# Low parts of 32 weight blocks from a negated copy and an accumulating DMA, in a two-layer network kernel

## The edit

For the blocks that `added` names, ScalarE writes a second copy of each piece, scaled by -1 and rounded, into `wlo`, and counts `neg_done`. GpSimd waits for that and issues a DMA that reads the block again from HBM and adds it to `wlo`; VectorE does nothing for them. The buffer of the raw block is free for the next load at `neg_done`. These are the plain blocks after the first output block, without down blocks 2 to 11 of each layer. In layer 1, the small rows that ScalarE's queue stored to HBM are stored from GpSimd's queue. Some semaphores are merged for it, and the spill and the later reload of x are put between the new DMAs in GpSimd's program. Core of the diff:

```diff
+        def added(w):
+            return w > W_OUT[0] and not strassen(w) and not (S[w_k[w]][0] == "down" and 2 <= S[w_k[w]][2] < 12)
+
+        OPS_LO = [0]
+        for w in range(nw):
+            OPS_LO.append(OPS_LO[-1] + (0 if added(w) else len(ring(w))))
+        ADDED = [sum(added(v) for v in range(w + 1)) for w in range(nw)]
+        ADDED_IN = [sum(added(v) and v % 2 == w % 2 for v in range(w + 1)) for w in range(nw)]
+
+        def low_ready(eng, w, i=None):
+
+            if added(w):
+                eng.wait_ge(low_in[w % 2], 16 * ADDED_IN[w])
+            else:
+                eng.wait_ge(lo_done, lin(OPS_LO[w + 1], PER_LO, i))
...
                 elif j >= 0:
-                    sp.wait_ge(lo_done, lin(OPS[w_ord[j] + 1], PER, i))
+                    if added(w_ord[j]):
+                        sp.wait_ge(neg_done, ADDED[w_ord[j]])
+                    else:
+                        sp.wait_ge(lo_done, lin(OPS_LO[w_ord[j] + 1], PER_LO, i))
...
+            def add_low(w, i=None):
+
+                pool.wait_ge(neg_done, ADDED[w])
+                src = block_source(w_k[w], i)
+                pool.dma_start(wlo[:, w % 2, :].rearrange("p (k n) -> p k n", n=src.shape[2]), src, accum_op=ALU.add) \
+                    .then_inc(low_in[w % 2], 16)
...
+            def store_rows(m):
+
+                pool.wait_ge(mod_row, m + 1)
+                for c in range(2):
+                    pool.dma_start(stored_at(m)[:, c], modrow[c:128:32, m % 2, :]).then_inc(tail_st[m % 2], 16)
...
+                if added(W_OUT[0] + j):
+                    add_low(W_OUT[0] + j)
...
+                    if t == 3 and i < 3:
+                        for w in range(2):
+                            first = (W_UP[0], W_IN1, W_UP[1])[i] + w
+                            if added(first):
+                                add_low(first)
...
+                if added(W_UP[layer] + 2):
+                    add_low(W_UP[layer] + 2)
+                for t in range(LAT):
+                    spill_x(layer, t)
+                for kind, n, i in mlp_steps(pool):
+                    w = w_ord[S.index((kind, layer, n))]
+                    if added(w + 1):
+                        add_low(w + 1, i)
+                    if (kind, n) == ("up", 2):
+                        spill_x(layer, LAT)
+                    if (kind, n) == ("down", 12):
+                        fetch_x_again(layer)
+                if added(w_ord[S.index(("down", layer, 15))]):
+                    add_low(w_ord[S.index(("down", layer, 15))])
...
+            add_low(W_IN1 + 2)
             for g in range(2, 4):
                 pool.wait_ge(pl_f, 2 * (g - 1))
                 pool.dma_start(ic[:, g % 2, :], A["t_icnt"][g].partition_broadcast(P)).then_inc(ic_ld[g % 2], 16)
-            pool.wait_ge(mod_tr, GATE_SUM[1])
-            load_gate_rows(2, 0)
-            pool.wait_ge(gate_rows_ld, 16 * 3)
+                add_low(W_IN1 + g + 1)
+            for m in range(M_TAIL, 48):
+                if m == 46:
+                    pool.wait_ge(mod_tr, GATE_SUM[1])
+                    load_gate_rows(2, 0)
+                    add_low(W_OUT[1])
+                store_rows(m)
+            add_low(W_OUT[1] + 1)
+            pool.wait_ge(sum_rows_ld, 16 * 6)
             load_gate_rows(3, 1)
             spread_gate(2)
+            add_low(W_OUT[1] + 2)
+            add_low(W_OUT[1] + 3)
...
             def first_units(i, w, half0, half1):
...
                     if f % 2 == 0:
-                        pe.wait_ge(lo_done, OPS[w + f // 2 + 1])
+                        low_ready(pe, w + f // 2)
...
                     act.activation(ring_piece(whi, w, g), piece(w, g), ACT.Copy).then_inc(hi_done, 1)
+                    if added(w):
+                        ins = act.activation(ring_piece(wlo, w, g), piece(w, g), ACT.Copy, scale=-1.0)
+                        if g == len(ring(w)) - 1:
+                            ins.then_inc(neg_done, 1)
...
-                tail_store(KT + f)
...
             def split_lo(w, i=None, ops=None):
 
+                if added(w):
+                    return
```

More of the change, by code:

```diff
@@ L277, in build @@
         raw_ld = [sem(f"raw_ld{n}") for n in range(RING0)]
-        hi_done, lo_done = sem("hi_done"), sem("lo_done")
+        hi_done, lo_done, neg_done = sem("hi_done"), sem("lo_done"), sem("neg_done")
+        low_in = [sem("low_in0"), sem("low_in1")]
         mod_main, mod_row, mod_tr, mod_out = sem("mod_main"), sem("mod_row"), sem("mod_tr"), sem("mod_out")
@@ L281, in build @@
         row_st = [sem("row_store0"), sem("row_store1")]
-        gate_rows_ld, vec_rows_ld = sem("gate_rows_ld"), sem("vec_rows_ld")
+        sum_rows_ld = sem("sum_rows_ld")
+        tail_st = [sem("tail_store0"), sem("tail_store1")]
         gate_cp, gate_out = sem("gate_cp"), sem("gate_out")
         gate_in = [sem("gate_ffn_in"), sem("gate_mix_in")]
-        ld_head, ld_vec, ld_lam, ld_small, ld_mix = (sem(n) for n in
-            ("ld_head", "ld_vec", "ld_lam", "ld_small", "ld_mix"))
+        ld_vec, ld_small, ld_mix = (sem(n) for n in
+            ("ld_vec", "ld_small", "ld_mix"))
         x_ld = [sem(f"x_ld{t}") for t in range(NT)]
@@ L293, in build @@
             ("xb_mm", "xb_ev", "cv_v", "cv_th", "cv_ok"))
-        ld_dt, ld_kc, ld_st, v_ev, mask_ok = (sem(n) for n in
-            ("ld_dt", "ld_kc", "ld_state", "v_ev", "mask_ok"))
+        ld_lam_dt, ld_kc, ld_st, v_ev, mask_ok = (sem(n) for n in
+            ("ld_lam_dt", "ld_kc", "ld_state", "v_ev", "mask_ok"))
         dt_w, dt_wl, dt_row, dt_cp, dt_mm, dt_v, dt_ok = (sem(n) for n in
@@ L462, in build, with block_source @@
         PER = 4 * len(PIECES) + 4 * 2
+        PER_LO = PER
+        def added(w):
[10 more added lines that the diff above has]
+                eng.wait_ge(lo_done, lin(OPS_LO[w + 1], PER_LO, i))
+        def block_source(k, i=None):
+            kind, layer, n = S[k]
+            if kind == "up":
+                c0 = n * BW if i is None else bass.ds(i * (4 * BW) + n * BW, BW)
+                src = A[f"w_up_l{layer}"][:, slice(c0, c0 + BW) if i is None else c0]
+            elif kind == "down":
+                r0 = (n // 2) * CHUNK
+                rows = slice(r0, r0 + CHUNK) if i is None else bass.ds(i * (2 * CHUNK) + r0, CHUNK)
+                src = A[f"w_down_l{layer}"][rows, (n % 2) * 512:(n % 2) * 512 + 512]
+            elif kind == "out":
+                src = A[f"w_out_l{layer}"][(n % 2) * 512:(n % 2) * 512 + 512, (n // 2) * 512:(n // 2) * 512 + 512]
+            elif kind == "pool":
+                src = A["pool_w_l1"].rearrange("g k n -> (g k) n")
+            elif kind == "mod":
+                src = A[f"w_mod_l{layer}"][:, n * BW:(n + 1) * BW]
+            else:
+                src = A[f"w_{kind}_l{layer}"][:, n:n + BW]
+            return src.rearrange("(k p) n -> p k n", p=P)
         def at_ring(buf, its, cols=None):
@@ L500, in rows_stored @@
             for n in range(2):
-                eng.wait_ge(row_st[n], 32 * ((m - M_MIX) // 2))
+                if m > M_TAIL:
+                    eng.wait_ge(tail_st[n], 32 * ((m - M_TAIL) // 2))
+                else:
+                    eng.wait_ge(row_st[n], 32 * ((m - M_MIX) // 2))
         def tail_bank(m):
@@ L530, in load @@
                 elif j >= 0:
-                    sp.wait_ge(lo_done, lin(OPS[w_ord[j] + 1], PER, i))
[L532 to L548, removed]
+                    if added(w_ord[j]):
+                        sp.wait_ge(neg_done, ADDED[w_ord[j]])
+                    else:
+                        sp.wait_ge(lo_done, lin(OPS_LO[w_ord[j] + 1], PER_LO, i))
+                src = block_source(k, i)
                 sp.dma_start(raw_block(k).rearrange("p (k n) -> p k n", n=src.shape[2]), src) \
                     .then_inc(raw_ld[raw_slot(k)], 16)
-            sp.dma_start(head[:], A["t_head"]).then_inc(ld_head, 16)
+            sp.dma_start(head[:], A["t_head"]).then_inc(ld_vec, 16)
             sp.dma_start(vec_rows[0:8, 0, :], A["c"].rearrange("a (k p) -> (a k) p", p=P)).then_inc(ld_vec, 16)
@@ L586, in _ @@
             for n, name in enumerate(("lam_q1_l0", "lam_k1_l0", "lam_q2_l0", "lam_k2_l0")):
-                pool.dma_start(lamv[:, n, :], A[name].partition_broadcast(P)).then_inc(ld_lam, 16)
+                pool.dma_start(lamv[:, n, :], A[name].partition_broadcast(P)).then_inc(ld_lam_dt, 16)
             steps = [0]
@@ L603, in _ @@
             pool.wait_ge(mod_main, M_MIX)
[L604 to L608, removed]
+            pool.dma_start(wdt[:], A["w_in_l0"][:, C_DT:C_DT + 16].rearrange("(k p) n -> p k n", p=P)).then_inc(ld_lam_dt, 16)
+            pool.dma_start(db[:, 0, :], A["dt_bias_l0"].rearrange("a h -> (a h)").partition_broadcast(P)).then_inc(ld_lam_dt, 16)
+            pool.dma_start(db[:, 1, :], A["a_log_l0"].rearrange("a h -> (a h)").partition_broadcast(P)).then_inc(ld_lam_dt, 16)
+            pool.dma_start(ssdc[:], A["t_ssd"].rearrange("p (a n) -> p a n", a=4)).then_inc(ld_lam_dt, 16)
```

(47 more changed lines are left out.)

## What the kernel has to compute

```python
for l in range(DEPTH):
    ...
    dc, dl = mixer of layer l (prompt, sample), ending in @ p["w_out"]
    ...
    xl = layer_norm(ALPHA * xl + ml[2] * dl, p["ln1_g"], p["ln1_b"])
    fl = sq_relu_mlp(modulate(xl, ml[3], ml[4]), p["w_up"], p["w_down"])
    xl = layer_norm(ALPHA * xl + ml[5] * fl, p["ln2_g"], p["ln2_b"])

def sq_relu_mlp(h, w_up, w_down):
    return jnp.square(jax.nn.relu(h @ w_up)) @ w_down
```

## The kernel as it stood

| | before |
|---|---|
| time, median of 3 runs | 1476.22 us (1473.55 to 1477.52) |
| profiled execution | 1473.62 us |
| span of its profile | 1471.8 us |
| PE (TensorE matmul) busy | 1405.8 us, 96% |
| DVE (VectorE) busy | 1039.6 us, 71% |
| ACT (ScalarE) busy | 542.7 us, 37% |
| POOL (GpSimd) busy | 79.1 us, 5% |
| chain that ended last | PE 80%, DVE 8%, ACT 5%, DMA 3%, issue 2% |
| DMA | mean 121 GB/s, 177.47 MB |

### Its profile

One profiled execution on the slowest core, in us unless ns is written; L12 is line 12 of the kernel. 1 busy time (PEld: TensorE's weight loads), 2 busy tenths in 40 slices (PEclk: granted clock), 3 DMA queues, 4 the chain that ended last, 5 costly groups with the idle time before them and its releaser, 6 DMA issues.

```text
span 1471.8 us, 22812 instructions
## 1 busy us (share of the span) xinstructions
PE 1405.8 (96%) x8806; PEld 1245.6 (85%) x8806; DVE 1039.6 (71%) x1645; ACT 542.7 (37%) x976; POOL 79.1 (5%) x146
## 2 busy tenths in 40 slices
PE   4999999899999999999999999989999999999996
PEld 3899988666788998998899879868999899889985
DVE  3694566677468976776776796757797677667678
ACT  3333353267435432332233244434443233223322
POOL 1300000011200000000000010001000000000001
PEclk8999999999999999999999999999999999999998
DMA  9701233596713322322221523542332232123141
GB/s 317 220 29 59 87 117 129 167 342 209 249 57 114 130 84 61 115 79 65 85 92 58 208 77 129 186 148 76 121 125 84 62 111 85 59 85 98 59 172 72
DMA packets 132300, 177.47 MB, mean 121 GB/s; under 512 B 4170, under 2 KB 104258, under 8 KB 131698
## 3 DMA queue, kind: packets, MB, share of 16 engines
q1 hardware_dynamic: 123250, 146.46, 31.0%
q0 software_dynamic: 7376, 26.76, 5.3%
q10 hardware_dynamic: 1584, 3.01, 0.5%
HBM read 166.94 MB, written 9.27 MB: 120 GB/s over the span
## 4 chain that ended last, share of the span: by engine, by line
PE 80%; DVE 8%; ACT 5%; DMA 3%; issue 2%; ACTq 0%; POOL 0%; SPq 0%; DVEq 0%
PE ps L779 40%; PE ps L1288 20%; PE ps L761 7%; PE ps L770 4%; PE ps L810 2%; DVE convT L1992 2%; PE ps L1105 2%; ACT h_full L1688 1%; DVE wlo L1896 1%; DMA gate_parts<-modrow 1%; ACT whi L1398 1%; ACT tmp L1688 1%; PE ps L1116 1%; ACT e_att L1608 1%; DMA raw<-in_w_mod_l 1%
## 5 line engine op out<-in xcount | busy, mean ns | idle before, releaser
L1398 ACT ACTIVATE whi<-raw 128x512 fp32r<-128x512 f32 (+2 forms) x186 | 175.4, 953 | 357.1 <-PE ps L779 294.0
L779 PE MATMUL ps<-whi,hid_hi 128*128 128x512 f32 x640 | 249.6, 390 | 0.0
L779 PE MATMUL ps<-wlo,hid_hi 128*128 128x512 f32 x640 | 249.2, 389 | 0.0
L779 PE MATMUL ps<-whi,hid_lo 128*128 128x512 f32 x640 | 249.1, 389 | 0.0
L1896 DVE TENSOR_TENSOR wlo<-raw,whi 128x512 fp32r<-128x512 f32 (+2 forms) x186 | 201.7, 1093 | 24.4 <-ACT whi L1398 21.0
L779 PE MATMUL ps<-whi,h_hi 128*128 128x256 f32 (+1 forms) x480 | 158.7, 331 | 8.7 <-DVE h_lo L2696 5.4
L2325 DVE TENSOR_TENSOR acc<-acc,ps 128x512 f32<-128x512 f32 x120 | 80.3, 684 | 122.0 <-PE ps L779 122.0
L779 PE MATMUL ps<-whi,h_lo 128*128 128x256 f32 (+1 forms) x480 | 153.9, 321 | 0.0
L779 PE MATMUL ps<-wlo,h_hi 128*128 128x256 f32 (+1 forms) x480 | 153.7, 320 | 0.0
L779 PEld LDWEIGHTS ps<-whi,hid_hi 128*128 128x128 f32 x640 | 120.1, 188 | 25.3 <-DVE wlo L1896 0.8
L779 PEld LDWEIGHTS ps<-whi,hid_lo 128*128 128x128 f32 x640 | 120.1, 188 | 25.2
(11 more groups left out here) (337 smaller groups left out, 2669.9 us busy)
## 6 DMA issues: line engine op xcount, KB each, us to landing
raw<-in_w_up_l SPq DMA_DIRECT2D x32, 1024.0 KB, 5.6
raw<-in_w_down_l SPq DMA_DIRECT2D x32, 1024.0 KB, 5.1
raw<-in_w_mod_l SPq DMA_DIRECT2D x28, 1024.0 KB, 5.5
raw<-in_w_in_l SPq DMA_DIRECT2D x12, 1024.0 KB, 5.3
raw_split<-in_w_mod_l SPq DMA_DIRECT2D x8, 1024.0 KB, 6.9
raw<-in_w_out_l SPq DMA_DIRECT2D x5, 1024.0 KB, 6.2
x_spill<-x_tok POOLq DMA_DIRECT2D x10, 512.0 KB, 2.9
x_tok<-x_spill POOLq DMA_DIRECT2D x10, 512.0 KB, 6.0
```

The costliest lines, as they stand in the source:

```text
L779: mm = pe.matmul(out, a_of(still, k), w_of(part, k), start=(first and k == 0 and part == 0 and still == 0), stop=(last and k == nk - 1 and ...
L1398: act.activation(ring_piece(whi, w, g), piece(w, g), ACT.Copy).then_inc(hi_done, 1)
```

## Expected

TensorE, busy 96% of the span, was taken to bound the kernel. Late low parts of 29, 6 and 3 us, less 4 us of VectorE's relief, summed to 34 us: 1510 us predicted, range 1484 to 1550.

## On the chip

Slower: a run takes 11.3% more time than it did.

The changed kernel takes 1642.24 us (1640.52 to 1642.90, 4 runs) against 1474.88 us before, measured beside it: a ratio of 1.113, with a 95% interval of 1.111 to 1.115. It is 167 us slower, far above the top of the predicted range.

A forecast was written before the change was run, and what follows sets the result against it.

The forecast's parts named there:

- The direction, and what the saving is worth: VectorE loses 32 subtractions, 73 us busy, nearly all off the chain; what matters is whether low parts arrive in time.
- the landing: The accumulating DMA for a low part was estimated to land in 7.5 us, issue included.
- the plain load from which the prediction started: A plain 1 MB load lands in 5.6 us; the estimate for the accumulating DMA was built on it.
- The seven places that were counted: First units after norms and third block, three times each, 29 us together; ahead of layer 1's output product, 6 us.
- the first block that TensorE works on after the norms: At the first units after the norms, the low part lands 4.5 us late, three times.
- the third block there: Third block after the norms: low part lands at 482.4, wanted at 477.26, so 5.1 us late, three times.
- layer 1's output product: Ahead of it, pass and DMA replace VectorE's 2.29 us; TensorE's start moves from 969.04 to about 975: 6 us.
- the other blocks have some 14.1 us and need about 13: All remaining changed blocks: the low part nearly fits the time available, adding 3 us in all.
- VectorE's relief: Fewer subtractions between the last down products and around the norms give back 4 us.

## Afterwards

### Why the prediction was wrong

**The main cause.** TensorE had to wait for low parts that land too late: 149.1 us in 19 waits for their DMA, none before, in a kernel that became 167 us slower. With VectorE making every low part again, and only the row stores and the other moved work left of the change, the kernel took 1475.37 us against 1475.32. With a negated copy ahead of VectorE's subtraction and no DMA it took 1493.29 us, 18 us more than before. The rest comes with the DMA that stands in VectorE's place.

**The direction, and what the saving is worth: right.** The prediction said that VectorE's saved subtractions lie off the chain and that the question is whether the low part is there in time. VectorE's busy time fell by 70 us, and no gain from that can be seen in TensorE's waits.

**Step that failed: the landing, put at 7.5 us with issue.** It was 11.8 us in the median. Three parts of it were seen by themselves. A copy from GpSimd's queue landed in 5.3 us at the least and 5.7 in the median with the next load of the raw buffer held back until then. The addition adds about 3 us (8.1 at the least and 9.0 in the median, the load again held back). A 1 MB load that starts at the same time adds about 3 more to the median (11.8, or 8.6 for the copy). The first is about that of the plain load from which the prediction started, the second was put too low, and the third was not in the sum at all, although the diff makes it certain: load and DMA are released by the same count of `neg_done` and start within a microsecond of each other. A copy in place of the addition brought the kernel from 1642.2 to 1587.8 us, holding the load back to 1595.6, and both to 1553.9.

The Trainium skill, in "DMA: Bandwidth & Descriptors", section "Bandwidth", gives 6.15 us for 1 MB from GpSimd's queue, descriptor work left out. The copies with the load held back landed in 5.3 us at the least and 5.7 in the median with their issue, so the measurement is the lower of the two. The Trainium skill, in section "SWDGE vs HWDGE vs iDMA" of the same page, says that transfers from different engines end up on the same 16 DMA engines and interleave there. By that rule, the trace agrees: the busy share was 0.94 with both, 0.71 with one.

**The seven places that were counted: right places, half the size.** The prediction counted the first block that TensorE works on after the norms (4.5 us late, three times), the third block there (5.1 us, three times) and layer 1's output product (6 us), 35 us. TensorE waited 11.0, 11.0 and 11.1; 8.8, 13.4 and 8.7; and 17.2 us, together 81.2. Some 11.7 us of that took the place of waits for split tokens that were there before (7.0 us became 0.7, and 5.4 us became none), so that about 70 us stand against the 35. The landing explains the difference: at these places the DMA took 12.0, 11.9 and 11.8; 10.8, 15.9 and 10.8; and 14.1 us, 34.8 us more than seven times 7.5. The two slowest, 15.9 and 14.1, ran beside two or more loads of 1 MB. At the two of 10.8 us the load matters least: with it held back they still took 10.0 us, beside the spill of x.

**Step that failed worst: "the other blocks have some 14.1 us and need about 13", 3 us in all.** TensorE waited 149.1 - 81.2 = 67.9 us for them. With only the 14 blocks away from the norms changed (up block 3, and down blocks 0, 1 and 12 to 15 of each layer) the kernel took 1537.13 us, 63 us more than before. There are two faults. Rounding, negation and landing (3.6, 0.3 until GpSimd issues, 11.8) add up to some 16 us, over the 14.1 us of a block even where the slot is whole (the slot is the time from when a block's place in the weight buffers is free, so that it can be rounded, to when TensorE wants it). And the slot is often not whole. Down block 12 follows a Strassen block, whose pieces fill seven of the eight places in the weight buffers, so its own place comes free late. The timeline of ScalarE in the changed kernel (start, duration, instruction, idle time before it and what ended that):

```profile
859.77 1.06 ACT L1467 ACTIVATE whi<-raw 128x1024 fp32r<-128x1024 f32 x1 [1.04 <-PE ps L1357]
860.74 1.04 ACT L1469 ACTIVATE wlo<-raw 128x1024 fp32r<-128x1024 f32 x1
863.23 1.06 ACT L1467 ACTIVATE whi<-raw 128x1024 fp32r<-128x1024 f32 x1 [1.45 <-PE ps L1357]
864.20 1.04 ACT L1469 ACTIVATE wlo<-raw 128x1024 fp32r<-128x1024 f32 x1
```

and TensorE's first matmul on that block:

```profile
876.50 0.79 PE L849 MATMUL ps<-whi,hid_hi 128*128 128x512 f32 x1 [8.02 <-DMA wlo<-in_w_down_l]
```

TensorE was ready at 876.50 - 8.02 = 868.5, only 5.3 us after the second half could be rounded at 863.23. VectorE's half block of 1.2 us had fitted there; a pass and a DMA could not, and one DMA for the whole block also waits for the later half. I had read the slot from a pair of up blocks and used it for all.

**Step left out: the clock.** The prediction has no term for it. The granted clock of the whole span fell from 0.989 to 0.944, and TensorE was busy 34.8 us longer with the same matmuls. Behind the 11.4 us wait at 399.8 the granted clock was 0.50 (1.2 of 2.4 GHz) until about 415 us and 1.00 again from 417 us. In the 15 us behind waits of 8.7, 11.0, 8.8 and 2.8 us the mean clock was 0.86, 0.87, 0.91 and 0.89, and it was 1.00 in the two stretches of 283 us that have no such wait. The Trainium skill says the same in "TensorE: Matmul & The Clock Gate", section "Part 1: The HAM clock gate": an idle array is set back to 1.2 GHz and returns to 2.4 GHz once it is kept busy; by that rule, the trace agrees.

**What came out smaller.** 15.6 us of other idle time went away, above all waits for split tokens next to the norms, which the later weights now hide: the six waits for `h_lo`, the tokens' low parts, ahead of the first units fell from 7.0 us to 0.7 us in three. As these tokens are ready while TensorE waits for the weights anyway, that is no gain of the change. The 4 us counted as VectorE's relief is within that, and can't be told apart from it.

**What stays open.** How the 18 us of the second pass divide over the places was read from one trace only. Why the addition itself takes 3 us more was not separated further; GpSimd's issue is 0.5 to 0.7 us of it (1.3 to 1.6 us with the addition, 0.75 to 0.95 without). What the spill of x costs the DMAs of the third up blocks was not tested either.

### What to carry to other kernels

Moving work off a half-idle engine is worth nothing by its busy time; what counts is the time from the last release to the last landing, against the shortest slot that any of its blocks has. Here a 2.3 us subtraction became a 1.9 us pass and an 11.8 us DMA in slots of 5 to 14 us. Read the slot at each kind of neighbour, look for transfers that the new signals will start at the same moment, and add the clock's loss to every wait that the change creates on TensorE.

### What the runs showed of the hardware

- A 1 MB DMA from HBM by GpSimd's queue landed in 5.3 to 5.7 us as a copy of a down block with no load beside it, and in 8.1 to 8.5 us when it added to its destination in SBUF. With a 1 MB load beside each, the medians over all blocks rose by about 3 us (5.7 to 8.6 for the copy, 9.0 to 11.8 with the addition).
- The load beside a single adding DMA hardly suffers: it mostly landed in 5.0 to 6.5 us, against medians of 5.1 to 5.6 for such loads before. Where a second load and adding DMA started 5 to 7 us after the first, while that still ran, the second load took 11.4 to 15.2 us; at the first of these places, at 403.6 us, the same load had landed in 5.9 us before the change.
- GpSimd's issue of the adding DMA takes 1.3 to 1.6 us, that of the copy 0.75 to 0.95 us.
- After a wait of 11.4 us, TensorE ran at half clock for some 5 us (411.2 to 416.5 us: 12 matmuls 0.43 us apart and not 0.23), so the wait cost about 2.5 us more than its length, an estimate from these spacings.
